# Transposing the normed rows of a two-layer trunk by DMA instead of by TensorE

## What was changed

Each unit of normed rows (128 x 2048 bf16) goes from xnb to xt by one transposing DMA on the SP queue. The TensorE transposes, their PSUM uses and the two copies out of them are gone. The transfer waits on SP for the scaled rows and for the place to be free, and for the fourth transfer before it; whoever waited for the transposes or copies waits for its semaphore. In the plan the event T moves up to follow its scale directly. The halo in front of xt grows from 4 to 16 columns, and R1 and R2 are allocated first, so that the places are aligned; wpx shares the place of st1 and st2.

```diff
     def T(self, c, i):
-        for half in range(2):
-            self.banks.take(self.banks.next("tr"), ("T", c, i, half))
-        self.group = ("T", c, i, 1)
+        self.turn_at[len(self.turn_of)] = (c, i)
+        self.turn_of[c, i] = len(self.turn_of)
         self.o.now("T", c, i)
...
         def n3(i):
             o.now("scale", "pf", i)
+            self.T("pf", i)
+            if i == 0:
+                o.now("xlhalo")
             o.now("xnstore", i)
...
-            steps += [(t, 2, lambda i=i: n2(i)), (t + 1, 1, lambda i=i: n3(i)), (4 * q + 4, 0, lambda i=i: n4(i))]
+            steps += [(t, 2, lambda i=i: n2(i)), (t + 1, 1, lambda i=i: n3(i))]
...
             def t2(s):
                 self.sq("en", s)
                 o.now("scale", "en", s)
+                if not over[0]:
+                    self.in_tmp.add(s)
+                self.T("en", s)
...
-                    o.later(8 * s + 14, lambda s=s: o.now("scale", c, s))
-                    o.later(8 * s + 20, lambda s=s: self.T(c, s))
+                    o.later(8 * s + 14, lambda s=s: scaled(c, s))
...
-            o.later(2 + d if d else 1, lambda: o.now("scale", ("nb", p), s))
-            o.later(5 + d if d else 3, lambda: self.T(("nb", p), s))
+            o.later(2 + d if d else 1, lambda: scaled(("nb", p), s))
...
-            if kind == "T":
-                _, c, i = ev
-                nrm = norms[c]
-                x = nrm.xnb[i % len(nrm.xnb)]
-                pe.wait_ge(dve_done, ("ident",))
-                pe.wait_ge(dve_done, ("scale", c, i))
-                for half in range(2):
-                    pt = opened(("T", c, i, half))[:, :].bitcast(BF16).rearrange("p (j d) -> p j d", j=8)
-                    for j in range(8):
-                        k = half * 8 + j
-                        ins = te.transpose(out=pt[:, j, :], in_=x[:, k * 128:(k + 1) * 128], identity=M.ident[:])
-                    ins.then_inc(*mm_done.tells(("T", c, i, half)))
...
-            elif kind == "T":
-                _, c, i = ev
-                use = uses["T", c, i, 0]
-                pt = M.bank[use.bank][:, :].bitcast(BF16).rearrange("p (j d) -> p j d", j=8)
-                act.wait_ge(mm_done, use.filled)
-                ta.activation(out=xdst(c, i, 0), in_=pt, func=AF.Copy).then_inc(
-                    *empties(use, act_done, ("T", c, i, 0)))
...
                 if i >= nx:
-                    dve.wait_ge(mm_done, ("T", c, i - nx, 1))
+                    dve.wait_ge(turned(c, i - nx), ("T", c, i - nx))
...
-            elif kind == "T":
-                _, c, i = ev
-                use = uses["T", c, i, 1]
-                pt = M.bank[use.bank][:, :].bitcast(BF16).rearrange("p (j d) -> p j d", j=8)
-                if c[0] == "nb" and c[1] < last_p and i == passes[c[1]] - 1:
-                    dve.wait_ge(act_done, ("xhlast", c[1]))
-                dve.wait_ge(mm_done, use.filled)
-                tv.tensor_copy(out=xdst(c, i, 1), in_=pt).then_inc(*empties(use, dve_done, ("T", c, i, 1)))
...
+            elif kind == "T":
+                _, c, i = ev
+                k, before = plan.turn_of[c, i], plan.turn_at.get(plan.turn_of[c, i] - 4)
+                if before is not None:
+                    sp.wait_ge(x_in[k % 4], ("T",) + before)
+                if c[0] == "nb":
+                    cell_over(c[1])
+                    if c[1] < last_p:
+                        sp.wait_ge(act_done, ("xhlast", c[1]))
+                elif c[0] == "ne":
+                    gmlp_over(c[1] - 1)
+                elif c == "en" and i not in plan.in_tmp:
+                    sp.wait_ge(mm_done, ("nk", 3))
+                sp.wait_ge(dve_done, ("scale", c, i))
+                ts.dma_start_transpose(out=xdst(c, i), in_=norms[c].xnb[i % len(norms[c].xnb)]).then_inc(
+                    *x_in[k % 4].tells(("T", c, i)))
```

More of the change, by code:

```diff
@@ L27 @@
 NSTAT = 12
+PAD = 16
 class Signal:
@@ L91, in dma_start, with dma_start_transpose @@
     def dma_start(self, *a, **k):
+        return self
+    def dma_start_transpose(self, *a, **k):
         return self
@@ L197, in __init__ @@
         self.norms, self.stat_of, self.slot_of = {}, {}, {}
+        self.turn_of, self.turn_at = {}, {}
         self.in_tmp = set()
@@ L428, in t2 @@
                     t1(7)
[L430 to L433, removed]
             t1(0)
@@ L438, in early_norm @@
                 o.later(3 * s + 5, lambda s=s: t2(s))
-                o.later(3 * s + 7, lambda s=s: t3(s))
         cn = ev = 0
@@ L519, in n3 @@
             o.now("scale", "fr", i)
+            self.T("fr", i)
             if i == 2:
@@ L549, in first_rows @@
             t = 4 * q + (1, 2, 2)[k]
-            steps += [(t, 2, lambda i=i: n2(i)), (t + 1, 1, lambda i=i: n3(i)),
-                      (4 * q + 4, 0, lambda i=i: self.T("fr", i))]
+            steps += [(t, 2, lambda i=i: n2(i)), (t + 1, 1, lambda i=i: n3(i))]
         self.spread(steps)
@@ L636, in out, with scaled @@
         nrow = 5 if l else 4
+        def scaled(c, s):
+            o.now("scale", c, s)
+            self.T(c, s)
         if l:
@@ L742, in __init__ @@
         sb = lambda n, s, d: es.enter_context(nc.sbuf_tensor("sb_" + n, s, d))
+        self.R1 = sb("xnT", [128, KC * (PAD + 128 * NM)], BF16)
+        self.R2 = sb("YT", [128, 32 * 128 * NM], BF16)
         self.w = [sb("w%d" % i, [128, 8, 512], BF16) for i in range(NW)]
@@ L774, in __init__ @@
         self.warm = sb("warm", [128, 1], F32)
-        self.st1 = sb("st1", [128, NM, 8], F32)
-        self.st2 = sb("st2", [128, NM, 8], F32)
+        st = sb("st", [128, 2 * NM * 8], F32)
+        self.st1 = st[:, 0:NM * 8].rearrange("p (a b) -> p a b", b=8)
+        self.st2 = st[:, NM * 8:2 * NM * 8].rearrange("p (a b) -> p a b", b=8)
+        self.wpx = st[:, 0:UNITS * 8].rearrange("p (a b) -> p a b", b=8)
         self.lnm = sb("lnm", [128, NM], F32)
@@ L820, in __init__ @@
         self.n = n
-        self.xt = view(M.R1, 0, [KC, 4 + T], BF16)
+        self.xt = view(M.R1, 0, [KC, PAD + T], BF16)
         self.yt = view(M.R2, 0, [32, T], BF16)
@@ L856, in x, with xunit @@
     def x(self, kc, u, m=1):
-        return self.xt[:, kc, 4 + u * 128:4 + (u + m) * 128]
-    def xhalf(self, half, u):
-        return self.xt[:, half * 8:half * 8 + 8, 4 + u * 128:132 + u * 128]
+        return self.xt[:, kc, PAD + u * 128:PAD + (u + m) * 128]
+    def xunit(self, u):
+        return self.xt[:, :, PAD + u * 128:PAD + 128 + u * 128]
 class Norm:
@@ L924, in emit @@
     gain_in, hg_in, ws_in, bs_in = (made[n][0] for n in ("gain_in", "hg_in", "ws_in", "bs_in"))
+    x_in = made["x_in"]
     consts_in, ident_in, wg_in = (made[n][0] for n in ("consts_in", "ident_in", "wg_in"))
@@ L940, in emit @@
         ne, nl = plan.ne, plan.nl
-        xl, xe = view(M.R1, 0, [KC, 4 + 128 * nl], BF16), view(M.R4, 0, [KC, 4 + 128 * ne], BF16)
+        xl, xe = view(M.R1, 0, [KC, PAD + 128 * nl], BF16), view(M.R4, 0, [KC, PAD + 128 * ne], BF16)
         kw = view(M.R2, 0, [4, prefix, 512], BF16)
-        a = Lay(M.R4, (KC * (4 + 128 * ne) * 2 + 31) // 32 * 32)
+        a = Lay(M.R4, (KC * (PAD + 128 * ne) * 2 + 31) // 32 * 32)
         kts, pacc = a.ring(4, [4, 384], BF16), a.ring(3, [384], F32)
@@ L979, in landed, with xdst @@
         return set_in[c if isinstance(c, str) else c[0]][plan.slot_of[c, i]]
-    def xdst(c, i, half):
-        hs = slice(half * 8, half * 8 + 8)
+    def xdst(c, i):
         if c == "pf":
@@ L986, in xdst, with turned @@
             t, u = (xe, u) if u < ne else (xl, u - ne)
-            return t[:, hs, 4 + u * 128:132 + u * 128]
+            return t[:, :, PAD + u * 128:PAD + 128 + u * 128]
         if c == "en" and i in plan.in_tmp:
-            return tmp[i][:, hs, :]
-        return S[0 if isinstance(c, str) else c[1]].xhalf(half, i)
+            return tmp[i]
+        return S[0 if isinstance(c, str) else c[1]].xunit(i)
+    def turned(c, i):
+        return x_in[plan.turn_of[c, i] % 4]
     def smn(c, i, k):
@@ L1031, in x_ready @@
             else:
-                pe.wait_ge(act_done, ("T", c, i, 0))
-                pe.wait_ge(dve_done, ("T", c, i, 1))
+                pe.wait_ge(turned(c, i), ("T", c, i))
         def x_units(c, u0, m):
@@ L1049, in gate_units @@
             if c == "pl":
-                return nl, lambda kc, s: xl[:, kc, 4 + s * 128:132 + s * 128], [("pf", s + 1) for s in range(nl)]
+                return nl, lambda kc, s: xl[:, kc, PAD + s * 128:PAD + 128 + s * 128], [("pf", s + 1) for s in range(nl)]
             if c == "pe":
-                return ne, lambda kc, s: xe[:, kc, 4 + s * 128:132 + s * 128], [("pf", pf_at[s]) for s in range(ne)]
+                return ne, lambda kc, s: xe[:, kc, PAD + s * 128:PAD + 128 + s * 128], [("pf", pf_at[s]) for s in range(ne)]
             n = passes[c[1]]
@@ L1108, in tensor_program @@
                     ins = te.matmul(P[:, 0:N], lhsT=ws[kc // 8][:, kc % 8, b * 128:(b + 1) * 128],
```

(43 more changed lines are left out.)

22 lines of the change are left out of this document (4 added, 18 removed).

## What the kernel has to compute

```python
def rmsnorm(x, g):
    xf = x.astype(jnp.float32)
    y = xf * lax.rsqrt(jnp.mean(xf * xf, axis=-1, keepdims=True) + EPS)
    return (y * g.astype(jnp.float32)).astype(x.dtype)

def mlstm_layer(xn, w_in, conv_w, conv_b, gate_b, head_g, w_out):
    p = xn @ w_in                       # 2048 -> 16400: q, k, v, o, z, gates
    qk = jax.nn.silu(causal_depthwise_conv(p[..., :o1], conv_w, conv_b))
    ...
    hc = mlstm_cell(q * (MLSTM_QKD ** -0.5), k, v, ig, lf)   # chunked scan with a carried state
    hc = hc * jax.nn.sigmoid(o)         # then a norm for each head, times head_g
    y = hc * jax.nn.silu(z)
    return y @ w_out                    # 4096 -> 2048

def gmlp_layer(xn, w_in, ln_g, ln_b, w_s, b_s, w_out):
    p = xn @ w_in                       # 2048 -> 12288: u, v, z
    u, v = gelu(u), layernorm(gelu(v))
    sv = einsum(w_s * mask, v) + b_s    # spatial mix within chunks of 128 tokens
    y = u * sv * jax.nn.silu(z)
    return y @ w_out                    # 4096 -> 2048

for i in range(2):
    xn = rmsnorm(h, norm_g[i])
    h = h + layer[i](xn, ...)
return rmsnorm(h, final_norm_g)
```

## Baseline

| | |
|---|---|
| median of 3 runs | 4786.23 us (4739.56 to 5484.35) |
| profiled execution | 4727.41 us |
| its span, slowest core (7) | 4723.7 us |
| spans of odd cores | 4716.5 to 4723.7 us |
| spans of even cores | 4665.1 to 4670.7 us |
| granted TensorE clock, mean | 0.992 |
| PE busy | 4604.0 us (97%) |
| PE weight load busy | 2347.3 us (50%) |
| DVE busy | 1637.5 us (35%) |
| ACT busy | 1480.9 us (31%) |
| POOL busy | 629.9 us (13%) |
| DMA | 520.48 MB, mean 110 GB/s |
| chain that ended last | PE 93%, DMA 3%, DVE 2% |

### Its profile

One profiled execution on the slowest core, in us unless ns is written; L12 is line 12 of the kernel. 1 busy time (PEld: TensorE's weight loads), 2 busy tenths in 40 slices (PEclk: granted clock), 3 DMA queues, 4 the chain that ended last, 5 costly groups with the idle time before them and its releaser, 6 DMA issues.

```text
span 4723.7 us, 68559 instructions; the slowest of 8 cores (4665.1 to 4723.7 us)
## 1 busy us (share of the span) xinstructions
PE 4604.0 (97%) x25992; PEld 2347.3 (50%) x25992; DVE 1637.5 (35%) x2973; ACT 1480.9 (31%) x2951; POOL 629.9 (13%) x843
## 2 busy tenths in 40 slices
PE   5999989999999999999999999999999999999998
PEld 3564444555555544444444445555555444455543
DVE  4870043343444411104444224443334211044322
ACT  4651133333333311342222214444343214322210
POOL 1000001222111111000000121121121110000001
PEclk8999999999999999999999999999999999999999
DMA  9564564545556468554545987556555686555588
GB/s 219 122 115 92 104 127 78 81 75 71 77 83 83 72 141 190 101 79 72 72 72 75 220 228 122 85 81 91 82 85 79 130 181 118 89 90 85 78 149 211
DMA packets 430589, 520.48 MB, mean 110 GB/s; under 512 B 14768, under 2 KB 375600, under 8 KB 423344
## 3 DMA queue, kind: packets, MB, share of 16 engines
q0 software_dynamic: 368144, 335.63, 49.6%
q1 hardware_dynamic: 44688, 148.65, 9.5%
q10 hardware_dynamic: 17424, 31.73, 2.0%
HBM read 791.01 MB, written 60.56 MB: 180 GB/s over the span
## 4 chain that ended last, share of the span: by engine, by line
PE 93%; DMA 3%; DVE 2%; issue 1%; ACT 1%; POOL 0%; DVEq 0%; ACTq 0%; SPq 0%; POOLq 0%
PE ps_PJ L1174 22%; PE ps_PJ L1269 18%; PE ps_PJ L1245 8%; PE ps_PK L1245 5%; PE ps_PJ L1165 4%; PE ps_PJ L1254 4%; PE ps_PJ L1108 3%; PE ps_PK L1254 3%; PE ps_PK L1174 3%; PE ps_PK L1165 3%; PE ps_PJ L1130 2%; PE ps_PN L1245 2%; PE ps_PN L1174 2%; PE ps_PN L1254 2%; PE ps_PN L1165 2%; PE ps_PK L1130 1%
## 5 line engine op out<-in xcount | busy, mean ns | idle before, releaser
L1174 PE MATMUL ps_PJ<-sb_w,sb_xnT 128*128 128x512 bf16 x4784 | 1074.8, 379 | 1.1 <-ACT sb_scr L1434 1.1
L1269 PE MATMUL ps_PJ<-sb_xnT,sb_w 128*128 128x512 bf16 (+1 forms) x4096 | 850.3, 366 | 0.0
L1174 PEld LDWEIGHTS ps_PJ<-sb_w,sb_xnT 128*128 128x128 bf16 x4784 | 462.0, 98 | 531.5 <-issue 1.5
L1269 PEld LDWEIGHTS ps_PJ<-sb_xnT,sb_w 128*128 128x128 bf16 x4096 | 395.5, 98 | 402.4
L1858 POOL DMA_DIRECT2D sb_w<-w_in x288 | 256.4, 896 | 2332.3 <-PE ps_PJ L1269 332.9
L1245 PE MATMUL ps_PJ<-sb_w,sb_YT 128*128 128x512 bf16 x1984 | 449.3, 380 | 4.9 <-DMA sb_w<-w_out 4.2
L1645 DVE SCALAR_TENSOR_TENSOR sb_scr<-ps_PJ,sb_convw,sb_scr 128x384 f32<-128x384 f32 (+1 forms) x504 | 284.1, 566 | 111.6 <-ACT sb_scr L1379 70.4
L1245 PEld LDWEIGHTS ps_PJ<-sb_w,sb_YT 128*128 128x128 bf16 x1984 | 193.7, 98 | 237.1 <-issue 8.2
L1245 PE MATMUL ps_PK<-sb_w,sb_YT 128*128 128x512 bf16 x1280 | 291.8, 379 | 0.0
L1165 PE MATMUL ps_PJ<-sb_xnT,sb_w 128*128 128x260 bf16 (+1 forms) x1536 | 221.4, 301 | 7.1 <-DMA sb_w<-w_in 6.9
L1254 PE MATMUL ps_PJ<-sb_w,sb_xnT 128*128 128x512 bf16 x944 | 210.4, 383 | 0.7 <-DMA sb_w<-w_in 0.7
(11 more groups left out here) (245 smaller groups left out, 5636.3 us busy)
## 6 DMA issues: line engine op xcount, KB each, us to landing
sb_w<-w_in POOLq DMA_DIRECT2D x224, 1024.0 KB, 13.3
sb_w<-w_out POOLq DMA_DIRECT2D x64, 1024.0 KB, 14.8
sb_w<-w_in POOLq DMA_DIRECT2D x64, 512.0 KB, 11.7
h_scr<-sb_scr ACTq DMA_DIRECT2D x105, 256.0 KB, 5.6
sb_scr<-h_scr SPq DMA_DIRECT2D x30, 768.0 KB, 11.0
sb_YT<-xp SPq DMA_DIRECT2D x16, 1024.0 KB, 11.0
sb_scr<-xm SPq DMA_DIRECT2D x60, 256.0 KB, 6.4
sb_scr<-h_scr SPq DMA_DIRECT2D x60, 256.0 KB, 7.9
```

Of the source, the lines that this page charges most:

```text
L1174: ins = te.matmul(P[:, :], lhsT=S[p].x(kc, s), rhs=ws[kc // 8][:, kc % 8, :], start=(kc == 0), stop=(kc == KC - 1))
L1269: ins = te.matmul(P[:, 0:m * 128], lhsT=ws[kc // 8][:, kc % 8, dc * 128:(dc + 1) * 128], rhs=S[p].x(kc, u0, m), start=(kc == 0), stop=(kc ...
```

## Expected

TensorE was taken to bound the kernel where the change acts late, full DMA engines the start. Terms -27 - 10 - 10 + 50 + 10 = +13 us gave 4795 us, range 4700 to 5010.

## Timing with the edit

The kernel now needs 1.9% more time.

The changed kernel takes 4827.84 us (median of 5), the kernel before, run beside it, 4744.88 us. The ratio is 1.0192, interval 1.0174 to 1.021: 0.0192 x 4745 = 91 us slower. The interval reaches just over 2%. The profiled execution has a span of 4824.0 us on its slowest core, again core 7.

The account below looks back on a forecast made before the run.

Parts of the forecast that it names:

- The 30 later units: Behind the start, 30 units off TensorE save 27 us that count fully, against 10 us for late weights.
- late weights: Between the layers, DMA at 0.82 mostly fits the added transfers, so weights coming late add only 10 us.
- TensorE's share: Whole kernel: 47 row units leave TensorE at 0.89 us each, 42 us in all, 27 us of it counting fully.
- The transfer's cost in DMA time: Each added 512 KB transfer, if 2048 pieces of 256 B, fills all engines at most 13 us, estimated 4 to 6.
- The start: At 0 to 100 us DMA is full; some ten prefix units at 5 us each lengthen it by about 50 us.
- TensorE time and waits saved: Some 10 us of TensorE time saved at the start, and 10 us for waits no longer blocking other matmuls.
- The units in front of the gMLP: Between the layers, 15 units at 0.89 us leave a TensorE-bound stretch; their transfers mostly fit, for 10 us of late weights.
- The rival: Transposing transfers take 13 us or more of all engines: 220 us at the start, 5020 us total; slower had chance 0.38.

## Review

### Why the prediction was right in its range and wrong in its size

The forecast was 13 us slower, 4795 us, in the range 4700 to 5010 us. Measured were 4827.84 us and 91 us slower (ratio 1.0192, interval 1.0174 to 1.021). The side, slightly slower, was right, and the ratio is just within 2%, with an interval that reaches over it. The sum was far too small. That the time lies only 33 us above the forecast is in part luck: the forecast started from 4786 us, the first median of the kernel before, which beside the changed kernel took 4745 us, and the range was 310 us wide. (4786 + 13 is 4799; the 4795 is a slip of 4 us.)

By the order in which the units, of 128 rows each, were put back on TensorE, the miss splits in two. The 17 units of the prefix, the stage at the start, were put at 30 us lost and cost 50. The 30 later units (8 ahead of the first cell, 15 in front of the gMLP, 7 for the next pass) were put at 17 us gained (27 of TensorE time less 10 of late weights) and cost 22 + 19 = 41 us. So 20 of the missing 78 us lie at the start, and 58 behind it.

**Main cause.** The transposed rows now come by transfers that take their turn on DMA engines that were nearly full before the change (a share of 0.96 to 1.03 from 25 to 100 us, and 1.02 from 1880 to 1910 us), in the two places where TensorE has nothing else to do but wait for them. In the changed kernel TensorE waits 23.6 us for transposed rows in front of the gMLP, and in the first 260 us it stands idle for 143.6 us in place of 57.7. With the 17 prefix units put back on TensorE, 50 of the 91 us came back (ratio 1.0086). With the 15 units in front of the gMLP put back as well, another 22 us did (1.0039). The last 19 us stay with the 15 other units and the new places in memory, which no run takes apart. The trace shows weights late by 13.6 and 14.3 us at the starts of the cells there, against 6.9 us of such waits before.

**TensorE's share: right for a unit, too high in the sum.** One unit was put at 0.89 us and all 47 at 42 us. TensorE's busy time fell by only 32.1 us. One reason can be read: the matmuls that stayed ran at a lower granted clock (0.86 in place of 0.95 in the first 260 us). During the first output projection 13.5 us came back: TensorE waited 4.7 and 2.2 us in front of transposes there before, and the rest is six units of transposes.

**The transfer's cost in DMA time: right.** A unit was estimated as 2048 pieces of 256 B and 4 to 6 us of all engines. Measured were 2080 packets and 4.2 us for each unit.

**The start: too small.** The step was that ten units of 5 us lengthen a DMA-bound start by 50 us, less 20 us of TensorE time and waits saved, so 30 us. The start became 68.8 us longer by the second half of the prefix, and 50 us of that are in the total. The DMA time as such was well sized: in the first 260 us the hardware queue's share is 54.5% in the changed kernel and 35.3% with the prefix on TensorE, 0.192 x 260 = 50 us. But a full engine's time is not the kernel's. With the bytes of these 17 transfers added to the kernel that transposes the prefix on TensorE, as transfers that no unit waits for, the second half of the prefix started 32.8 us later. It started 31.0 us later again once the units had to wait for their own transfers (on the other odd cores 31.9 to 40.1 us and 19.5 to 29.2 us). So the 50 us of engine time made the start 32.8 us longer, not 50, and the part that was left out of the forecast, the landing time, made up for it and more. The first matmul shows it: 69.8 us with the transfers on its path, 38.1 us with the same load off its path, 39.4 us before. Behind it the prefix runs in a loop: matmul of three units, ScalarE's conv, square, scale, transfer, next matmul. In the second batch VectorE had the third unit scaled by 89.2 us, and it landed at 109.45 us. Each of the first batches adds to the delay: they started 30.4, 44.7 and 52.0 us later than before.

**The units in front of the gMLP: wrong sign.** This is the step that failed outright. They were credited with 0.89 us each because their stretch is TensorE-bound, with DMA at 0.82, and a charge of 10 us for late weights was thought enough. The next stage needs these units just behind their scale, though. At the first such seam the issue of the fourth of eight transfers held the SP queue for 13.73 us, the rows landed 18.46 us after its start, and TensorE waited 7.50 us for them. The stage behind the first output projection took 14.8 us more: 8.1 us of waits for rows, 3.9 us for ScalarE, and matmuls at a lower granted clock (0.96 in the 200 us around it, against 0.98). The whole group cost 22 us net where 13 us were to be gained. What was missed is that a share of 0.82 over 140 us says nothing of its end: from 1880 to 1910 us the share was 1.02 already before the change.

**The rival, a transfer of 13 us or more on all engines: not so.** It is 4.2 us. Nor is the transposing to blame, as far as the intervals tell. With plain copies of the same bytes, for all but six units in pieces of the same 256 B, the kernel takes 4820.68 us, ratio 1.0154 (1.011 to 1.0199), against 1.0192. By the Trainium skill (Advanced Engine Details and Errata, X-Bar Transpose (TRN2)) transposing transfers are as fast as regular ones. The total agrees within its interval; in engine time they cost 4.2 us against 2.8 us here, where the measurement decides.

**Other explanations that fell.** The copy of the halo moved up in ScalarE's order and stopped that engine for 26.3 us; put back, it returned 7 us of the start, and the ratio was 1.017 (1.0147 to 1.0193). And the transfers were not slow because of the row loads ahead of them on the same queue: issued from ScalarE's queue the 17 prefix transfers landed 17.4 us after their issue in the median, against 9.7 with the same order on SP, and the kernel took 4863.27 and 4871.14 us against 4826.72 and 4833.75 us. That order, with the transfers one or two steps later, was also no faster than the changed kernel's 4827.84 us. By the Trainium skill (DMA: Bandwidth & Descriptors, Issuing engines are not separate DMA queues) all issuing engines share the same 16 DMA engines, and the trace agrees: the first matmul came at 67.42 us with them on ScalarE's queue and at 67.49 with them on SP.

What stays open is how sharply load and landing can be told apart. The run with added transfers also let each one hold the queue for the one before, and its ratio of 1.0134 (1.0105 to 1.0164) touches at its edge the 1.0086 (1.0063 to 1.0109) of the run without them. Open is also what the last 19 us are, as said above.

### What to carry to other kernels

Work moved from an engine to a DMA must be priced three times: the engine time it frees, the DMA time it takes, and the time from its issue to its landing, wherever a stage starts with it. The last is paid again in each turn of a loop in which the next rows wait for the last matmul, and it depends on what else is in flight (here 4.3 us at the least, 9.1 in the median, 27.8 at the most for 4.2 us of engine time). Read the DMA share at the very place where the rows are needed, and not over the stage around it. Keep such a transfer where the rows are ready well ahead of their use; at the start of the kernel and at the seam between two layers 0.89 us of TensorE was the cheaper way.

### What the runs showed that was not expected

An issue can hold its queue for much longer than it takes by itself. The 47 transposing issues took from 1.4 to 18.3 us of the SP queue each. The plain copy's own issue took 0.6 to 0.8 us at the start, but the store behind the first took 12.25 us and the one behind the fourth 21.02 us. This looks like a wait for room that shows up in whichever issue comes next, though no row names what it waits for; it delays loads and stores that have nothing to do with it. In the order of events the transfer stands ahead of its unit's store and of the next row load, and both wait with it.

TensorE's clock adds to the loss at the start, by how much no run separates. In the changed kernel, where it worked 12.24 of the 40 us before, the granted clock is 0.67 between 100 and 140 us, towards the lower of its two levels (1.2 and 2.4 GHz); in the kernel before, where it had worked 29.73 of the same 40 us, it is 0.96 there.
